# GpSimd's weight parts in operations of 256 columns in place of 512, in a hybrid S5/GLA layer

### What is the reference?

```python
def hybrid_layer(x, ...):
    h = rmsnorm(x, g_mix)
    z = h @ w_in                                   # u, q, k, v, r, a_low, gate_s5, gate_gla
    y5, ... = s5_mixer(u, ...)                     # diagonal complex state space, 32 groups
    z5 = gelu(y5)
    o5 = z5 * sigmoid(z5 @ w_s5_glu)
    glog = log_sigmoid(a_low @ w_gate_up + b_gate) / 16
    og, ... = gla_mixer(q, k, v, glog, ...)        # gated linear attention, 4 heads
    og = rmsnorm_per_head(og) * g_gla_norm * silu(r)
    merged = sigmoid(gate_s5) * (o5 @ w_s5_br) + sigmoid(gate_gla) * (og @ w_gla_br)
    x = x + merged @ w_out
    h2 = rmsnorm(x, g_ffn)
    x = x + square(relu(h2 @ w_ff1)) @ w_ff2
    return rmsnorm(x, g_final), states
```

### Which lines change?

In the mixer each of GpSimd's two operations on a block of 128 x 512, and in the feed-forward its one operation, becomes two operations on columns 0 to 255 and 256 to 511, one behind the other. The semaphores are counted up by the second of the two only, so that nobody is told of a half. The number of these operations goes from 1072 to 2144 (672 low parts of the feed-forward and 400 operations of the mixer, each doubled); no other engine's instructions change.

```diff
@@ split(g), mixer: both parts of a block
-                pool.tensor_tensor(w_hi[:, s, :], rw, zero[:, :].to_broadcast([P, WB]), ALU.subtract).then_inc(w_high, 1)
+                for c in (0, WB // 2):
+                    last = pool.tensor_tensor(w_hi[:, s, c:c + WB // 2], rw[:, c:c + WB // 2],
+                                              zero[:, :].to_broadcast([P, WB // 2]), ALU.subtract)
+                last.then_inc(w_high, 1)
                 pool.wait_ge(w_high, g + 1)
-                pool.tensor_tensor(w_lo[:, s, :], rw, w_hi[:, s, :].bitcast(F32), ALU.subtract
-                                   ).then_inc(w_split[s], 1)
+                for c in (0, WB // 2):
+                    last = pool.tensor_tensor(w_lo[:, s, c:c + WB // 2], rw[:, c:c + WB // 2],
+                                              w_hi[:, s, c:c + WB // 2].bitcast(F32), ALU.subtract)
+                last.then_inc(w_split[s], 1)
@@ feed-forward: low parts
                 pool.wait_ge(w_high, HALVES * MIXER_BLOCKS + f + 1)
-                pool.tensor_tensor(w_lo[:, s, :], raw(s), w_hi[:, s, :].bitcast(F32), ALU.subtract
-                                   ).then_inc(w_split[s], 1)
+                for c in (0, WB // 2):
+                    last = pool.tensor_tensor(w_lo[:, s, c:c + WB // 2], raw(s)[:, c:c + WB // 2],
+                                              w_hi[:, s, c:c + WB // 2].bitcast(F32), ALU.subtract)
+                last.then_inc(w_split[s], 1)
```

### Where does the old version spend its time?

How to read it: one execution, slowest core, us unless ns; L and a number is a source line. 1 busy time by engine, 2 the same in 40 slices (tenths; PEclk the granted TensorE clock), 3 DMA queues, 4 the chain that set the end, 5 groups by cost and what they waited for, 6 DMA issues and landing times.

```text
span 2797.2 us, 44337 instructions
## 1 busy us (share of the span) xinstructions
PE 2681.8 (96%) x16558; PEld 2513.9 (90%) x16558; DVE 1915.2 (68%) x3321; ACT 1125.8 (40%) x1950; POOL 1582.4 (57%) x1205
## 2 busy tenths in 40 slices
PE   6999999997999999999999999999999998999997
PEld 4778887786999999999989999989999998999997
DVE  8856566463512666657467877878888779887876
ACT  4212321422232223142255445565555456555544
POOL 3534543564545343355447766766776666776673
PEclk9989999999999999999999999999999999999998
DMA  4455556866455545886234444565455666555554
GB/s 146 158 147 132 133 152 219 248 170 199 142 125 122 132 112 170 235 262 160 75 94 135 138 138 136 136 214 160 147 147 155 173 186 203 141 159 151 156 160 129
DMA packets 280516, 440.40 MB, mean 157 GB/s; under 512 B 27088, under 2 KB 167280, under 8 KB 280176
## 3 DMA queue, kind: packets, MB, share of 16 engines
q1 hardware_dynamic: 190448, 271.29, 33.0%
q0 software_dynamic: 34816, 67.12, 11.2%
q10 hardware_dynamic: 55040, 99.18, 10.9%
HBM read 381.32 MB, written 123.28 MB: 180 GB/s over the span
## 4 chain that ended last, share of the span: by engine, by line
PE 76%; DVE 11%; DVEq 4%; issue 4%; DMA 3%; ACT 1%; ACTq 1%; SPq 0%
PE ps L918 23%; PE ps L920 23%; PE ps L919 22%; DVE r_h L2279 4%; DVE f_h L2279 2%; PE ps L1097 1%; DVEq L2987 1%; DMA f_g<-x_scratch 1%; DVE f_z L2279 1%; DVEq L2982 1%; DVE f_g L2279 1%; PE ps L1182 1%; PE ps L1215 1%; DVEq L2977 1%; DVE r_m L2279 1%
## 5 line engine op out<-in xcount | busy, mean ns | idle before, releaser
L919 PE MATMUL ps<-r_h,w_hi 128*128 128x348 f32 (+3 forms) x2632 | 896.1, 340 | 0.0
L851 POOL TENSOR_TENSOR w_hi<-w_raw,zero 128x512 fp32r<-128x512 f32 x200 | 253.4, 1267 | 717.7 <-PE ps L920 683.1
L908 POOL TENSOR_TENSOR w_lo<-f_g,w_hi 128x512 fp32r<-128x512 f32 x336 | 468.3, 1396 | 221.7 <-ACT w_hi L1930 221.0
L908 POOL TENSOR_TENSOR w_lo<-w_raw,w_hi 128x512 fp32r<-128x512 f32 x336 | 464.4, 1385 | 218.4 <-ACT w_hi L1930 217.4
L918 PE MATMUL ps<-r_h,w_hi 128*128 128x512 f32 (+3 forms) x1520 | 532.9, 351 | 19.7 <-DVE r_h L2279 14.4
L920 PE MATMUL ps<-r_h,w_lo 128*128 128x512 f32 (+3 forms) x1520 | 528.6, 348 | 0.0
L919 PEld LDWEIGHTS ps<-r_h,w_hi 128*128 128x128 f32 x2632 | 500.0, 190 | 28.4 <-issue 0.7
L918 PE MATMUL ps<-r_o,w_hi 128*128 128x348 f32 (+1 forms) x1344 | 437.8, 326 | 19.2 <-issue 10.6
L920 PE MATMUL ps<-r_o,w_lo 128*128 128x348 f32 (+1 forms) x1344 | 433.8, 323 | 0.0
L2279 DVE TENSOR_TENSOR f_z<-f_z,ps 128x348 f32<-128x348 f32 (+3 forms) x704 | 346.3, 515 | 94.6 <-PE ps L920 93.3
L918 PE MATMUL ps<-r_z,w_hi 128*128 128x352 f32 (+3 forms) x1120 | 378.6, 338 | 12.8 <-DVE f_h L2279 10.8
(11 more groups left out here) (376 smaller groups left out, 4330.2 us busy)
## 6 DMA issues: line engine op xcount, KB each, us to landing
w_raw<-wpack SPq DMA_DIRECT2D x344, 256.0 KB, 2.8
f_g<-wpack SPq DMA_DIRECT2D x144, 256.0 KB, 2.7
w_raw<-up_sums SPq DMA_DIRECT2D x102, 256.0 KB, 2.6
f_g<-down_sums SPq DMA_DIRECT2D x102, 256.0 KB, 2.7
up_sums<-wpack POOLq DMA_DIRECT2D x48, 512.0 KB, 6.9
down_sums<-wpack POOLq DMA_DIRECT2D x48, 512.0 KB, 7.9
f_g<-up_sums SPq DMA_DIRECT2D x90, 256.0 KB, 2.7
w_raw<-down_sums SPq DMA_DIRECT2D x90, 256.0 KB, 2.7
```

The source lines that it names most:

```text
L851: pool.tensor_tensor(w_hi[:, s, :], rw, zero[:, :].to_broadcast([P, WB]), ALU.subtract).then_inc(w_high, 1)
L908: pool.tensor_tensor(w_lo[:, s, :], raw(s), w_hi[:, s, :].bitcast(F32), ALU.subtract).then_inc(w_split[s], 1)
L919: pe.matmul(out, wh, l, start=False, stop=False, skip_group_check=more)
```

### What were the times without the change?

| | |
|---|---|
| median of 3 runs | 2792.2 us (2789.92 to 2797.39) |
| profiled execution: time, span | 2799.96 us, 2797.2 us |
| mean granted TensorE clock | 0.984 of full speed |
| busy TensorE / its weight loads | 2681.8 us (96%) / 2513.9 us (90%) |
| busy VectorE, ScalarE, GpSimd | 1915.2 us (68%), 1125.8 us (40%), 1582.4 us (57%) |
| chain that ended last | TensorE 76%, VectorE 11% and its sequencer 4%, issue 4%, DMA 3% |
| GpSimd `w_lo`, feed-forward (672) | 1385 to 1396 ns mean, 440 us idle ahead of them, waiting for ScalarE's `w_hi` |
| GpSimd `w_hi` / `w_lo`, mixer (200 each) | 1267 / 1460 ns mean, 718 us idle ahead of them, 683 us of it waiting for TensorE |

### What happened to the run time?

Faster: a run takes 1.1% less time than it did.

The changed kernel takes 2762.29 us (median of 5 runs, 2759.15 to 2764.61) where the kernel before took 2792.41 us in as many: 30 us less, a ratio of 0.9887 (95% interval 0.9873 to 0.9901).

A forecast was written before the change was run, and what follows sets the result against it. TensorE was taken to set the feed-forward's end, so the change pays only through VectorE, which feeds it at the seams. 11 us there plus 2 us in the mixer made 13 us less: 2779 us, 8 in 10 within 2764 to 2797.

The forecast's parts named there:

- The mechanism: VectorE and GpSimd seem to exclude each other on operations with two SBUF inputs; surplus on r_h alone 165 us.
- Steady stretches give nothing, since TensorE is full there: Feed-forward between the passes' ends: no gain, TensorE being busy 198.99 of 200 us.
- Near 28% less of 40 us: Feed-forward seams: a held VectorE operation takes 1.15 us at most against 1.6; applied to TensorE's idle time, 11 us.
- The mixer's 2 us: Mixer: 2 us allowed as gain, since its GpSimd mostly waits for TensorE.
- The cost: GpSimd: each extra start about 0.1 us, 1072 times, some 107 us, off the path.
- The feared outcome: GpSimd retakes the port before VectorE, or low parts come late at seams: near 2803 us; slower 0.12.

### Why was the prediction right in direction and wrong in size?

**The main cause.** The prediction had 13 us less, 11 in the feed-forward and 2 in the mixer; 30 us were measured, nearly all of them in the feed-forward. There GpSimd's low part of a weight block holds up VectorE's subtraction r_h, whose result TensorE needs at the start of each down product (one with `w_ff2`), so that TensorE stalls at the seams, where one product follows another. With the operations split in the feed-forward alone the kernel took 2764.89 us against 2795.28, which is 30.4 us less and as much as the whole change gained (30 us); split in the mixer alone it took 2791.82, about 3.5 us less (2 to 7 by the interval). With the feed-forward's GpSimd operation cut to 16 of its 512 columns (and the mixer split) it took 2742.12, and r_h went from 1033 to 518 ns: the lateness is GpSimd's.

**The mechanism was predicted, and holds.** The prediction read from the rows that VectorE and GpSimd exclude each other on operations with two SBUF inputs. Every r_h that met a running low part (191 of 336 before, 209 after) ended 0.37 to 0.50 us after the end of it, every other took 0.50 to 0.52 us in all, and f_z, with an input in PSUM, took 507 ns before and 515 after. The Trainium skill, page "SBUF — State Buffer", section "SBUF: two separate sides", says the same: a VectorE instruction with two SBUF inputs contends with a GpSimd instruction that reads SBUF, and whichever of them starts first has the shared pair of ports for its whole instruction. The traces agree, in both directions: the second half of a low part that met r_h took 1.02 us in place of 0.75.

**"Steady stretches give nothing, since TensorE is full there" failed.** The prediction took the stretches between the passes' ends to be limited by TensorE's own work, because TensorE showed 198.99 of 200 us busy there. Yet this stretch became 2.1 us shorter, at a granted clock of 1.00 both times: the 1.0 us of idle time went, and 1.1 us of busy time for the same matmuls with it, which points to waiting that the profile counts as busy (it models the ends of matmuls). A group of 28 blocks, four products of seven, took 54.0 us before and 53.4 after. Over the feed-forward TensorE's idle time fell by 22 us and its busy time by 13.5, of which an estimated 5.5 us are a clock that stood lower for longer in the profiled execution of before, and some 8 us hidden waiting of this kind. Seams of the steady groups, 18 in three passes at 0.46 to 0.82 us, gave 10.7 us between the two profiled executions (by the starts of ScalarE's high parts, block for block), where the prediction had none. Another 6.2 us came in the same groups ahead of these seams, 5.2 of them in five groups of the second and third pass: there the chain of before runs through a load (`f_g<-x_scratch`, 4.6 to 5.5 us) and VectorE's operations around it, and the chain of the changed kernel doesn't. Busy share near 100% is no proof that a stretch can't be shortened; the period of a repeated group is the better measure.

**"Near 28% less of 40 us" failed as a term of the sum.** The prediction let a held r_h fall from 1.6 to 1.15 us, 28%, and took the same share off 40 us of TensorE's idle time at the passes' seams. It made 11 us for the feed-forward; 30.4 were measured. Both factors were wrong. The lost time was more than the idle time shown, as said of the steady stretches, and a share of a wait isn't a share of a stall: r_h of a steady seam was shortened by a third, from 1.60 to 1.05 us, but the stall behind it was only about 0.5 us long and went away whole (with low parts of 16 columns, where r_h took 0.52 us, the group took 53.4 us too). The other 18.8 us of the feed-forward's 35.6 between the two profiled executions lie at the starts (10.7) and ends (8.0) of the three passes, where several VectorE operations stand in a row: the first down product of a pass gained 2.0 to 2.5 us, the one that follows the last up product at once 2.3 to 3.4 us. Of the 59.6 us of idle time that the whole feed-forward showed 22 us went, which is 37% and not 28.

**The mixer's 2 us** lie at the lower end of what was measured (2 to 7 us).

**The cost was mostly off the path, as predicted, and larger.** Each split operation costs a second start: 1.30 us became 2 x 0.746 us in the feed-forward (medians), 0.19 us more and not 0.1; GpSimd's busy time grew by 286 us, with the waits for VectorE in it. TensorE waited for a low part for only 1.4 us in the whole feed-forward. At the start of the last pass, though, the chain of the changed kernel runs through eight halves and the load behind them, which the chain of before doesn't; what this costs was not isolated.

```profile
2288.79 8.05 POOL w_lo L914 x8
2296.85 4.67 DMA f_g<-wpack
```

On the price of a column: the Trainium skill, page "GPSIMD Engine Reference", section 3.1, gives about 2.6 cycles for each element of such a two-input operation, by its clock of 1.2 GHz an estimate of 2.17 ns; the traces show (1302 - 746) / 256 = 2.17 ns for each column (medians of 512 and 256 columns), so it agrees.

**The feared outcome did not come.** The prediction's other side was that GpSimd takes the port again before a waiting VectorE operation gets in. It did not: all 40 r_h that met a first half ended 0.37 to 0.41 us after it, so VectorE had the turn at the boundary and GpSimd's second half waited.

**What the prediction did not see: the phase.** The prediction took the wait to follow from the length of the GpSimd operation alone. With 8 and then 504 columns in the feed-forward, the kernel took 2768.62 us, 26.7 less than before and as good as halves within the intervals, though the second operation is nearly whole. r_h does not come at random: at a seam followed through the traces it arrives 0.26 to 0.29 us after GpSimd's operation starts, because ScalarE's high part of the weights releases GpSimd and ScalarE's next operation releases r_h; in the kernel before 92% of the 191 r_h that met a low part came within its first 0.65 us, its first half. A boundary soon after the start lets it in. With the order turned round (504, then 8) r_h of the first pass took 1155 ns, as before (1129), and its steady seams gained nothing; in the last pass the engines had fallen into another phase (r_h met the 504 columns 37 times of 112, against 90 in the first), r_h took 728 ns, and the kernel as a whole took 2782.47 us against 2795.4. Why the phase changed there is open. So where the boundary lies against the arrival decides for r_h, and halves are one way to have it near enough; for operations that arrive otherwise the length counts too: VectorE's operation that applies the relu and the norm's root to the hidden units (128x348) took 661 ns with halves, 835 with 8 and 504, and 923 before.

### What carries over to other kernels?

An operation of GpSimd that is off the critical path still sets how long VectorE is held up on operations with two SBUF inputs; look for VectorE groups whose mean is far above that of the same size with a PSUM operand, and split the GpSimd operation so that a boundary falls soon after VectorE arrives, as far as GpSimd has time to spare. Before writing off a stretch as full, compare the period of its repeated group with the sum of its matmuls: here 0.5 to 0.8 us at a seam, hardly visible in the busy share, made 10.7 us. A gain from letting a late operation in earlier is at most the smaller of what it saves and the stall behind it, not a percentage of all idle time.

### What did the runs show of the hardware that was not expected?

A waiting r_h got the turn at every boundary between two GpSimd operations that stand one behind the other: all 40 that met a first half of 256 columns, and all 99 that met one of 8 columns (0.2 us at the shortest) in the kernel with 8 and 504. What remains after the changed kernel's split is still large: some 20 us lie between it (2762.29 us) and the kernel whose feed-forward low parts are of 16 columns (2742.12 us). How much of it is VectorE's waiting and how much GpSimd's own time at the starts of the passes is open. And VectorE and GpSimd, both released by ScalarE, stayed in one phase over several groups: the r_h of three groups in a row took 1.60, 1.61 and 1.61 us.
